# The weight stream of a decoder layer, stored as two planes of 4096-byte runs

## The edit

In DRAM a piece becomes two planes. The first plane holds tiles 0 and 1 of all 128 partitions, the second tiles 2 and 3; a row of a plane is 4096 bytes at a pitch of 4608. The transfer of a piece reads, for each partition, one run from either plane, and puts both beside each other in the slot as before. The bytes in a slot, the number of transfers and all work of the engines are as they were. The first piece is stored and read as before, but for its shape; the last piece's three parts read from the planes.

```diff
-PITCH = 4 * COLS + 256
+HALF = 2 * COLS
+PITCH = HALF + 128
...
-                    first, second = (weights[0].rearrange("a c -> (a c)")[P * half * k:P * half * (k + 1)].rearrange("(r c) -> r c", c=half) for k in range(2))
+                    first, second = (weights[0].rearrange("k a c -> (k a c)")[P * half * k:P * half * (k + 1)].rearrange("(r c) -> r c", c=half) for k in range(2))
...
-                    sp.dma_start(slot[:, 0:half], weights[p, :, 0:half]).then_inc(last_landed, 16)
+                    sp.dma_start(slot[:, 0:half], weights[p, 0, :, 0:half]).then_inc(last_landed, 16)
...
-                        sp.dma_start(slot[:, cols], weights[p, :, cols]).then_inc(landed, 16)
+                        sp.dma_start(slot[:, cols], weights[p, 1, :, COLS * i:COLS * (i + 1)]).then_inc(landed, 16)
                     continue
-                sp.dma_start(slot, weights[p, :, 0:PIECE * COLS]).then_inc(piece_landed[SLOT[p]], 16)
+                sp.dma_start(slot.rearrange("a (k c) -> a k c", k=2), weights[p, :, :, 0:HALF].rearrange("k a c -> a k c")
+                             ).then_inc(piece_landed[SLOT[p]], 16)
...
-    padded = np.pad(np.stack(pieces), ((0, 0), (0, 0), (0, PITCH - PIECE * COLS)))
+    planes = np.stack(pieces).reshape(len(pieces), P, 2, HALF).transpose(0, 2, 1, 3)
+    padded = np.pad(planes, ((0, 0), (0, 0), (0, 0), (0, PITCH - HALF)))
```

## The program it belongs to

```python
u = rms_norm(h, norm1_w[l])
proj = jnp.matmul(u, w_in[l])                       # 2048 x 6152
mq, mk, mv, mo, mi, mf, aq, ak, av = jnp.split(proj, split_points, axis=-1)
hm = mlstm_chunkwise(...)                           # 4 heads
ha = ...dilated_window_attention(...)               # 8 heads, three patterns
h = h + jnp.matmul(jnp.concatenate([hm, ha], axis=-1), w_out[l])      # 2048 x 2048
u2 = rms_norm(h, norm2_w[l])
ff = jax.nn.silu(jnp.matmul(u2, w_gate[l])) * jnp.matmul(u2, w_up[l]) # 2048 x 5632, twice
h = h + jnp.matmul(ff, w_down[l])                   # 5632 x 2048
```

## Baseline

| | before |
|---|---|
| median of 3 runs | 562.85 us (562.51 to 589.6) |
| profiled execution, slowest core (core 6) | span 564.5 us (cores 560.3 to 564.5) |
| TensorE matmul busy | 457.5 us, 81% |
| VectorE, ScalarE, GpSimd busy | 113.9, 101.9, 26.2 us |
| bytes moved by one core | 186.08 MB in 26,557 packets |
| read from HBM | 185.37 MB, 329 GB/s over the span |
| mean granted TensorE clock, by core | 0.990 to 1.000 |

### One profiled run, no edit

How to read it: one execution, slowest core, us unless ns; L and a number is a source line. 1 busy time by engine, 2 the same in 40 slices (tenths; PEclk the granted TensorE clock), 3 DMA queues, 4 the chain that set the end, 5 groups by cost and what they waited for, 6 DMA issues and landing times.

```text
span 564.5 us, 7142 instructions; the slowest of 8 cores (560.3 to 564.5 us)
## 1 busy us (share of the span) xinstructions
PE 457.5 (81%) x3086; PEld 252.4 (45%) x3086; DVE 113.9 (20%) x230; ACT 101.9 (18%) x188; POOL 26.2 (5%) x34
## 2 busy tenths in 40 slices
PE   1999999999999999999996667766766666657575
PEld 1999577877877857345332222212221222212122
DVE  2862753666343000120000000000000000000001
ACT  3841642444423212001000000000000000000000
POOL 0360000100000000120000000000000000000000
PEclk9999999999999999999999998899999999999999
DMA  8999999999999999999999999999999999999992
GB/s 237 325 343 341 336 344 326 346 338 342 336 340 329 338 340 341 345 337 333 329 338 340 344 341 340 331 340 340 344 340 341 333 339 341 336 342 343 331 341 97
DMA packets 26557, 186.08 MB, mean 330 GB/s; under 512 B 3104, under 2 KB 3488, under 8 KB 4256
## 3 DMA queue, kind: packets, MB, share of 16 engines
q1 hardware_dynamic: 26304, 185.57, 97.0%
q10 hardware_dynamic: 224, 0.07, 0.1%
HBM read 185.37 MB, written 0.26 MB: 329 GB/s over the span
## 4 chain that ended last, share of the span: by engine, by line
DMA 48%; PE 45%; DVE 4%; ACT 1%; issue 1%; POOL 0%; SPq 0%; DVEq 0%
PE bank L798 13%; DMA raw_x<-weights 12%; DMA raw_b<-weights 12%; DMA area_a<-weights 11%; PE bank L767 7%; DMA raw_own<-weights 7%; PE bank L768 6%; PE bank L769 6%; DMA raw_late<-weights 6%; PE bank L823 3%; PE bank L813 3%; DMA raw<-weights 2%; PE bank L872 2%; PE bank L1072 1%; PE bank L863 1%; DVE area_c L1231 1%
## 5 line engine op out<-in xcount | busy, mean ns | idle before, releaser
L798 PE MATMUL bank<-raw_late,area_c 128*64 128x512 f32 x276 | 68.0, 610 | 28.2 <-DMA raw_late<-weights 28.2
L798 PE MATMUL bank<-raw_x,area_c 128*64 128x512 f32 x200 | 50.5, 625 | 16.4 <-DMA raw_x<-weights 16.2
L1486 DVE COPY area_e<-bank 128x512 f32<-128x512 f32 x11 | 7.6, 692 | 269.2 <-PE bank L798 269.2
L749 ACT ACTIVATE area_e<-bank 128x512 f32<-128x512 f32 x11 | 6.6, 597 | 252.9 <-PE bank L798 252.9
L798 PE MATMUL bank<-raw,area_c 128*64 128x512 f32 x160 | 38.4, 601 | 17.0 <-DMA raw<-weights 17.0
L798 PEld LDWEIGHTS bank<-raw_late,area_c 128*64 128x64 f32 x276 | 18.4, 137 | 71.3 <-issue 43.0
L798 PE MATMUL bank<-raw_b,area_c 128*64 128x512 f32 x120 | 29.4, 601 | 14.2 <-DMA raw_b<-weights 14.2
L798 PEld LDWEIGHTS bank<-raw_x,area_c 128*64 128x64 f32 x200 | 13.4, 141 | 47.1 <-issue 23.9
L767 PE MATMUL bank<-u_store,w_hi 128*128 128x256 f32 x64 | 19.4, 304 | 12.3 <-DVE w_lo L1210 12.3
L798 PEld LDWEIGHTS bank<-raw,area_c 128*64 128x64 f32 x160 | 10.4, 136 | 41.8 <-issue 22.6
L798 PE MATMUL bank<-area_a,area_c 128*64 128x512 f32 x80 | 19.3, 601 | 8.8 <-DMA area_a<-weights 8.8
(11 more groups left out here) (244 smaller groups left out, 630.9 us busy)
## 6 DMA issues: line engine op xcount, KB each, us to landing
raw_x<-weights SPq DMA_DIRECT2D x45, 1024.0 KB, 31.9
raw<-weights SPq DMA_DIRECT2D x39, 1024.0 KB, 32.6
raw_late<-weights SPq DMA_DIRECT2D x39, 1024.0 KB, 33.5
raw_b<-weights SPq DMA_DIRECT2D x27, 1024.0 KB, 30.8
area_a<-weights SPq DMA_DIRECT2D x14, 1024.0 KB, 33.1
raw_own<-weights SPq DMA_DIRECT2D x7, 1024.0 KB, 33.6
raw_x<-xw SPq DMA_DIRECT2D x2, 1024.0 KB, 11.5
raw<-weights SPq DMA_DIRECT2D x2, 512.0 KB, 10.2
```

The source lines that it names most:

```text
L798: mm = pe.matmul(ps[T * k:T * k + T, :], tile(k), w[:, k, :], start=start and T * k >= added, stop=stop, skip_group_check=added > 0)
L1486: dve.tensor_copy(up_sb, bank[ffn_bank(g, 1)][:, :]).then_inc(up_copied, 1)
```

## A guess before measuring

The prediction took the weight transfers, filling the DMA engines, as the bound. With bytes unchanged, 1,376 more runs per engine were to add 1 or 2 us, and two planes to cost or give about as much: likeliest 564.0 us, range 555 to 588.

## On the chip

Slower: a run takes 3.0% more time than it did.

The changed kernel takes 580.56 us (median of 4 runs, 580.33 to 601.24) against 563.55 us for the kernel before (median of 4 runs by then): 1.0302 times as long, 95% interval 1.0282 to 1.0322. That is 17.0 us. The upper end of either range comes from a disturbed execution, which the ratio leaves out.

What follows compares the result with a forecast made beforehand.

Steps and rivals of the forecast that it cites:

- What bounds the kernel: Whole span: the weights' queue keeps the 16 DMA engines 97.0% busy; the time follows the weight stream's rate one for one.
- How much more there is to do: Weight pieces: 172 pieces of 1 MB each turn 128 runs into 256, so 1,376 more runs on each engine.
- What one more run costs: On each DMA engine: 10 ns a run would be 14 us, 0 ns nothing; expected 1 or 2 us in all.
- Two planes instead of one: Memory reads of a piece: nearby addresses in two planes might cost or give about as much, 1 or 2 us.
- A dearer issue stays hidden: Issue of pieces: a transfer lands some 32 us after issue, about ten are under way, so dearer issue costs nothing.
- The way to slower: Weight stream: if the 6% deficit between 8 and 14 us is the short runs', 35 us more; over 2% slower 0.25.

## Looking back

### Why the prediction was right on the bound and wrong on the price of a run

The main cause: the change gives each of the 16 DMA engines 1,376 more runs to move, a run costs an engine about 9 ns beside the time of its bytes, and the engines, full from end to end, bound the kernel. 1,376 x 9 ns = 12.4 us of the 17.0 us (563.55 to 580.56 us, ratio 1.0302). Some 3 us more came from reading the two planes in turn, for a reason that stays open, and the last 1 or 2 us are not accounted for. The forecast was 564.0 us, 1 or 2 us more than before, within 555 to 588 us. The time fell inside the range, but the loss was about ten times the one expected: a change of less than 2% had been given 0.67, and the loss of over 2% that came 0.25.

**What bounds the kernel: right.** The prediction had the weight transfers as the bound, with the DMA engines full from end to end, so that the time would follow their rate one for one. In the windows from 50 to 550 us, at a DMA share of 0.99 to 1.00, the rate fell from between 334 and 342 GB/s to between 327 and 332, and the last piece landed at 570.6 instead of 556.7 us. The bytes did not change: 185.57 MB through the queue in both kernels.

**How much more there is to do: right.** It counted 1,376 more runs on each engine. The page counts 48,320 packets instead of 26,304; the difference, over 16, is 1,376.

**What one more run costs: this step failed.** The prediction noted that 10 ns each would be 14 us, and then expected 1 or 2 us in all, since a run of 4096 bytes fills an engine for some 190 ns and the memory, read by eight cores at once, was thought to set the rate. That is, it took the engine to have slack in which a cost per run would hide. It had none. The packets of the traces, those of 7168 and 1024 bytes from a kernel with its rows cut unevenly, show an engine that either moves at its own pace or waits: 8192 bytes take 309 ns in the median, 7168 take 272, 4096 take 159, 2048 take 84 and 1024 take 46, which is 75 ns for 2048 bytes and 9 ns for the run. The waiting on top, mean less median, came to 76 ns for each 8192 bytes before and 74 ns after, so the longer work at the engine's own pace hardly ate into it. The mean rate of about 338 GB/s lies well below the 424 GB/s that 16 engines would reach at 309 ns a run. That gap looked like room in which a cost could hide, but it was the waiting, and the cost of the runs came on top.

The runs bear it out from four sides. With the two runs beside each other in one plane the kernel took 577.66 us (ratio 1.0250), with a row cut into 7168 and 1024 bytes 576.63 us (1.0231), with each plane's half of a piece as a transfer of its own 578.63 us (1.0259), and with four runs of 2048 bytes, three times as many more, 598.67 us (1.0626), 34.5 us above before where 9 ns a run give 37. Whole runs of 8192 bytes read from two planes in turn took 563.87 us against 564.15: no loss without more runs.

The term could have been read before the change: the kernel before holds packets of 2048, 4096 and 8192 bytes, and the line through their medians of 84, 159 and 309 ns has the 9 ns as its rest. The Trainium skill, on the page "DMA: Bandwidth & Descriptors", section "Why small descriptors are slow (HBM only)", states a fixed overhead of about 3 cycles per packet, and in "Where 436 GB/s comes from" a fabric clock of 850 MHz. That the cost is fixed and added to the bytes, these traces bear out; its size they do not: 3 cycles are 3.5 ns, and by that figure alone the change would have cost an estimated 5 us; 9 ns a packet were measured. The same page gives about 10.5 ns for each packet of the smallest transfers, under "Measured (HBM→SBUF, 128 partitions, SWDGE, issued from GpSimd)", close to the 9 ns measured here.

**Two planes instead of one: nearly right in size, open in cause.** The prediction gave two planes another 1 or 2 us, as a cost or a gain to the memory. The change stands some 3 us above the kernels that have as many runs but do not take a partition's two from two planes in turn (1.0302 against 1.0250 and 1.0259, with intervals of 0.002 either way). The effect is there and small. It does not show as slower packets: a packet of 4096 bytes took 196.1 ns in the mean in the changed kernel and 197.0 with both runs in one plane. It shows between them. In the profiled executions the packets of the weights filled 96.7% of 578.3 us on the changed kernel's slowest core and 97.5% of 576.1 us with one plane, and over all cores an engine was without a packet for 16.6 us against 11.7 (13.0 in the kernel before). These are one execution each, and why the engines had no packet for longer is not shown.

**A dearer issue stays hidden: right.** For the ring of slots with the most pieces, SyncE's issue of a piece took 2.9 us in the median instead of 0.67, and only some seven pieces were in flight instead of ten (each landed 23.4 us after its issue instead of 32). Four such issues, of 2.8 to 3.4 us, even stand in the chain of waits between 33 and 46 us, yet the queue moved 326 GB/s at a share of 0.99 from 14 to 50 us. Some issues took no more than 0.4 us, so the long ones may be SyncE waiting for room in the queue, which no run isolates. Holding the kernel before to seven in flight, with landings after 21.7 us, left it at 563.57 us, ratio 0.9999: seven pieces keep the engines as full as ten. The time of the issue itself was not changed on its own. With both runs in one plane it was as long, 2.9 us, so it does not explain the 3 us of the two planes.

**The way to slower: right in kind, too large.** As its strongest way to a loss the prediction took the 313 to 320 GB/s between 8 and 14 us as the price of 4096-byte runs, which gave 598 us. The changed kernel moves 327 to 332 GB/s with nothing but such runs in its steady part, some 2% less than the kernel before and not 6%, so most of that deficit was the start's. Even four runs of 2048 bytes held 317 to 319 GB/s.

### What to carry to other kernels

Where the DMA engines are full, count the contiguous runs as well as the bytes: here each run added 9 ns to its engine, at 1 KB as at 7 KB, and splitting runs of 8192 bytes in two cost 2 to 3%. A mean rate below that of an undisturbed packet was no slack here; compare the median and the mean time of a packet at two sizes, and see whether the waiting goes with the bytes. A shallower queue, by contrast, cost nothing here: the share stayed at 0.99 to 1.00 with seven pieces in flight.

### What the runs showed of the hardware

- The time of a packet on its engine is a straight line over its size: 46, 84, 159, 272 and 309 ns in the median for 1024, 2048, 4096, 7168 and 8192 bytes, and 9 ns for the 4-byte packet that ends a transfer. The few packets of 1024 bytes in the kernel before, which belong to other transfers, had a median of 69 ns, and the shortest took 44.
- The waiting on top goes with the bytes and hardly with the count: 76, 74 and 72 ns for each 8192 bytes in one, two and four runs, and 77 ns for a run of 7168 with one of 1024.
- The number of pieces in flight fell with the number of runs in each: landings after 32, 23.4 and 17.6 us for 128, 256 and 512 runs. At 128 runs a limit of seven in flight cost no time.
- Two cores of the changed kernel ran TensorE at a mean granted clock of 0.94 (0.81 in one stretch) and yet ended at 576.2 and 578.3 us where the other six ended between 573.6 and 577.3. In the stretch at 0.81 the matmuls filled 37.7 us of 50, so TensorE still waited for weights.
